# Moving a LayerNorm variance, a group of SiLUs and the last copies within a fused decoder layer

### What is the reference?

```python
def mixer(h, ...):
    proj = h @ w_in                                    # u_a, u_b, z, x/B/C, dt
    u = u_a * sigmoid(u_b)
    v = causal_dwconv(conf_buf, u, conf_dw_w, conf_dw_b)      # width 31
    mu = mean(v); vc = v - mu                          # LayerNorm over 1024 channels
    v = silu(vc * rsqrt(mean(vc * vc) + EPS) * g + b)
    xbc = silu(causal_dwconv(ssm_buf, xbc, ssm_conv_w, ssm_conv_b))   # width 4
    y, h_new = ssd_scan(xs, dt, a, bs, cs, h0, 128)    # two prompt chunks, and the sample
    y = rmsnorm_per_group((y + d_skip * xs) * silu(z))
    return concat([v, y]) @ w_out, ...

x = x + mixer(rmsnorm(x))
x = x + hier_moe(rmsnorm(x))       # 32 experts, 2 for each token
y = rmsnorm(x)                     # final norm
```

### What does the change do?

Three things move. The square of the centred v, its quarter sums and their total go from the stretch between `scan_a(0)` and z tile 7 to the stretch around `hpT` and `yo`; the square's buffer becomes the one of the transposed input (`ht`), and VectorE's reciprocal and scaling of v go behind its work for the sample's scan. The SiLUs of x/B/C are done in one go behind z tile 5 and behind the last convolution tap, with one wait on TensorE's side, and the turn through 8 banks begins three jobs earlier, at `xT`. At the end of the experts the copies of the last two experts' rows go from VectorE to ScalarE, ahead of its test for an overflow of expert slots.

```diff
@@ -105,12 +105,12 @@
     jobs += z(0) + z(1)
     jobs += [(("xtail", q), "act") for q in range(3)] + [(("xs", q), "act") for q in range(3)]
     jobs += z(2) + [(("mean4",), "act")] + z(3) + [(("mean",), "dve")] + z(4) + z(5)
-    jobs += scan_a(0) + z(6) + [(("var4",), "act")] + scan_a(1) + [(("eb", q), "act") for q in range(2)]
-    jobs += [(("var",), "act")] + z(7)
+    jobs += scan_a(0) + z(6) + scan_a(1) + [(("eb", q), "act") for q in range(2)] + z(7)
     jobs += [((kind, 0, q), "act") for kind in ("yd", "st") for q in range(2)]
     jobs += [(("xT2",), "dve"), (("bc2",), "dve"), (("ac2",), "act"), (("seg2",), "act")]
     jobs += [(("eb2", g), "act") for g in range(G)]
-    jobs += [(("hpT", q), "act") for q in range(2)] + [(("yo", q), "dve") for q in range(2)]
+    jobs += [(("hpT", q), "act") for q in range(2)] + [(("var4",), "act")] + [(("yo", q), "dve") for q in range(2)]
+    jobs += [(("var",), "act")]
     jobs += [((kind, 1, q), "dve") for kind in ("yd", "st") for q in range(2)]
     jobs += [(("yds", g), "dve") for g in range(G)]
     for b in range(NB):
@@ -131,7 +131,7 @@
 
 JOBS = bank_jobs()
 J = {name: n for n, (name, _) in enumerate(JOBS)}
-N_CONV = J[("ac", 0)]
+N_CONV = J[("xT", 0, 0)]
 OUT_JOBS = [("out", r, q) for r in range(2) for q in range(2)] + [("outs",)]
 
 
@@ -288,7 +288,7 @@
 
         h0 = [ring[:, (N_MIX + c // 4) % R, D * (c % 4):D * (c % 4) + D].rearrange("p (b n) -> p b n", b=NB)
               for c in range(NC)]
-        vsq = yt
+        vsq = ht
         rs = ra[:, 0:2 * T].rearrange("p (g t) -> p g t", g=G)
         sq = rb[:, 0:NC * T].rearrange("p (c t) -> p c t", c=NC)
 
@@ -869,12 +869,10 @@
             def scan_a(r):
                 tt = toks(r)
                 for q in range(2):
-                    pe.wait_ge(S("xact"), q + 1)
                     pt = take(pe, "xT", r, q)
                     for k in range(4):
                         ins = pe.transpose(pt[:, P * k:P * k + P], xc[:, 4 * q + k, tt], ident[:, :])
                     ins.then_inc(filled, 1)
-                pe.wait_ge(S("xact"), 3)
                 pt = take(pe, "bc", r)
                 for g in range(G):
                     pe.transpose(pt[:, P * g:P * g + P], xc[:, NC + g, tt], ident[:, :])
@@ -970,10 +968,9 @@
             z_tile(4)
             z_tile(5)
 
+            pe.wait_ge(S("xact"), 1)
             scan_a(0)
             z_tile(6)
-            pe.wait_ge(S("vsq"), 1)
-            chunk_sums("var4", [vsq[:, c, :] for c in range(NC)])
             scan_a(1)
             for q in range(2):
                 pt = take(pe, "eb", q)
@@ -983,7 +980,6 @@
                         ins = pe.matmul(pt[64 * hh:64 * hh + 64, P * k:P * k + P],
                                         bc(dta[:, 1, hd:hd + 1], [P, HD]), tri[:, :], start=True, stop=True)
                 ins.then_inc(filled, 1)
-            total("var", lnr)
             z_tile(7)
             scan_b(0)
             scan_sample()
@@ -993,6 +989,8 @@
                 for k in range(4):
                     ins = pe.transpose(pt[:, P * k:P * k + P], hp[:, 4 * q + k, :], ident[:, :])
                 ins.then_inc(filled, 1)
+            pe.wait_ge(S("vsq"), 1)
+            chunk_sums("var4", [vsq[:, c, :] for c in range(NC)])
             after_read(pe, "hpT", 1)
             for q in range(2):
                 pt = take(pe, "yo", q)
@@ -1000,6 +998,7 @@
                     ins = pe.matmul(pt[:, P * k:P * k + P], hpt[:, 4 * q + k, :], xc[:, NC + G + q, toks(1)],
                                     start=True, stop=True)
                 ins.then_inc(filled, 1)
+            total("var", lnr)
             scan_b(1)
             pe.wait_ge(S("mdone"), 3)
             for g in range(G):
@@ -1447,24 +1446,21 @@
                 .then_inc(S("xcs"), 1)
             act.wait_ge(S("xcs"), 1)
             act.activation(xc[:, :, TP:T], xc[:, :, TP:T], ACT.Silu).then_inc(S("xact_s"), 1)
+            for c in range(3, 6):
+                z_tile(c, ACT.Silu)
+            act.wait_ge(S("xconv"), XC_N)
             for q in range(3):
-                z_tile(3 + q, ACT.Silu)
-                act.wait_ge(S("xconv"), 4 * q + 4)
                 v = xc[:, 4 * q:4 * q + 4, 0:TP]
-                act.activation(v, v, ACT.Silu).then_inc(S("xact"), 1)
+                ins = act.activation(v, v, ACT.Silu)
+            ins.then_inc(S("xact"), 1)
 
             scan_a(0)
-            act.wait_ge(S("x_out"), 16 * (1 + SH))
-            act.wait_ge(S("v_mean"), 1)
-            act.activation(vsq, vv[:, :, :], ACT.Square).then_inc(S("vsq"), 1)
             z_tile(6, ACT.Copy)
-            quarters("var4", lnr)
             scan_a(1)
             for q in range(2):
                 act.activation(eb[:, 4 * q:4 * q + 4, :], c4(got(act, "eb", q)), ACT.Exp).then_inc(free["act"], 1)
-            act.activation(lnr, got(act, "var")[:, 0:T], ACT.Sqrt, scale=1.0 / D, bias=ssq[:, 7:8])\
-                .then_inc(free["act"], 1)
             z_tile(7, ACT.Copy)
+            act.wait_ge(S("x_out"), 16 * (1 + SH))
             for q in range(2):
                 act.activation(yt[:, 4 * q:4 * q + 4, toks(0)], c4(got(act, "yd", 0, q)), ACT.Copy)\
                     .then_inc(free["act"], 1)
@@ -1480,8 +1476,13 @@
                 act.activation(ebd[:, 4 * g:4 * g + 4, :],
                                got(act, "eb2", g)[:, 0:32].rearrange("p (c b) -> p c b", c=4), ACT.Exp)\
                     .then_inc(free["act"], 1)
+            act.wait_ge(S("v_mean"), 1)
+            act.activation(vsq, vv[:, :, :], ACT.Square).then_inc(S("vsq"), 1)
             for q in range(2):
                 act.activation(hpt[:, 4 * q:4 * q + 4, :], c4(got(act, "hpT", q)), ACT.Copy).then_inc(free["act"], 1)
+            quarters("var4", lnr)
+            act.activation(lnr, got(act, "var")[:, 0:T], ACT.Sqrt, scale=1.0 / D, bias=ssq[:, 7:8])\
+                .then_inc(free["act"], 1)
             after_read(act, "in", "z", 7)
             act.activation(zz[:, 6:8, :], zz[:, 6:8, :], ACT.Silu).then_inc(S("z_done"), 1)
             act.wait_ge(S("v_norm"), 1)
@@ -1554,6 +1555,20 @@
                 wait(act, S("dn_done"), 2 * i)
                 act.activation(hidt, job_bank("hidden", i)[:, :].rearrange("p (k s) -> p k s", k=4), ACT.Copy)\
                     .then_inc(S("hidt"), 1)
+            wait(act, S("added"), NE // 2 - 1)
+            act.activation(ssq[:, 6:7], ssq[:, 7:8], ACT.Sqrt)
+            rows_back(NE - 2)
+
+            def half_back(pt, q):
+                for h in range(2):
+                    ins = act.activation(yo[own_half[1], 512 * q + 256 * h:512 * q + 256 * h + 256],
+                                         pt[CAP * h:CAP * h + CAP, 0:256], ACT.Copy)
+                return ins
+
+            act.wait_ge(S("dn_half"), 1)
+            half_back(job_bank("down", NE - 1), 0).then_inc(S("yo_half"), 1)
+            act.wait_ge(S("dn_done"), NE)
+            half_back(job_bank("hidden", NE // 2 - 1), 1).then_inc(S("yo"), 1)
             over = act.value_load(mcount[0:1, 0:1], min_val=0, max_val=T)
             with act.If(over > CAP):
                 with act.Fori(0, MAXPASS - 1) as q:
@@ -1564,8 +1579,6 @@
                         act.wait_ge(S("sl_hT"), n + 1)
                         act.activation(hidt_more, b_t[:, 0:4 * CAP].rearrange("p (k s) -> p k s", k=4), ACT.Copy)\
                             .then_inc(S("sl_hidt"), 1)
-            act.activation(ssq[:, 6:7], ssq[:, 7:8], ACT.Sqrt)
-
             def square3(m, i, to):
                 act.wait_ge(S("summed"), i + 1)
                 act.activation(junk, acc[m][:, :], ACT.Square, accum_out=to).then_inc(S("sq3"), 1)
@@ -1721,10 +1734,6 @@
             scan_in(1)
             scan_mul(1)
 
-            after_read(dve, "var")
-            link(dve.reciprocal(lnr, lnr))
-            tt_(vv[:, :, :], vv[:, :, :], bc(lnr.unsqueeze(1), [P, NC, T]), ALU.mult).then_inc(S("v_norm"), 1)
-
             h8 = lambda t: t.rearrange("p (h c) -> p h c", h=8)
             pt = got(dve, "xT2")
             tt_(h8(xdt2), h8(pt[:, :]), bc(dtk2.unsqueeze(2), [P, 8, HD]), ALU.mult).then_inc(free["dve"], 1)
@@ -1738,6 +1747,10 @@
             tt_(h8(xw2), h8(xdt2), bc(dte2.unsqueeze(2), [P, 8, HD]), ALU.mult).then_inc(S("xw2"), 1)
             tt_(bm, bc(bt2.unsqueeze(1), [P, NB // 2, NS]), bc(bmask4[:, :].unsqueeze(2), [P, NB // 2, NS]), ALU.mult)\
                 .then_inc(S("bm"), 1)
+
+            after_read(dve, "var")
+            link(dve.reciprocal(lnr, lnr))
+            tt_(vv[:, :, :], vv[:, :, :], bc(lnr.unsqueeze(1), [P, NC, T]), ALU.mult).then_inc(S("v_norm"), 1)
 
             after_read(dve, "eb", 1)
             for q in range(2):
@@ -1980,23 +1993,6 @@
                         tokens(i + 1, h)
                 wait(dve, S("added"), i - 1)
                 places(i % 2, pair_tok[:, i:i + 1], pair_w[:, i:i + 1]).then_inc(S("places"), 1)
-
-            def half_back(pt, q):
-                for h in range(2):
```

(14 more changed lines are left out.)

### What does the profiler show before the change?

One profiled execution on the slowest core, in us unless ns is written; L12 is line 12 of the kernel. 1 busy time (PEld: TensorE's weight loads), 2 busy tenths in 40 slices (PEclk: granted clock), 3 DMA queues, 4 the chain that ended last, 5 costly groups with the idle time before them and its releaser, 6 DMA issues.

```text
span 808.2 us, 8774 instructions
## 1 busy us (share of the span) xinstructions
PE 772.8 (96%) x3510; PEld 368.1 (46%) x3510; DVE 273.2 (34%) x624; ACT 157.7 (20%) x310; POOL 139.2 (17%) x168
## 2 busy tenths in 40 slices
PE   3999999999999999989999999999999999899896
PEld 3777677767843334534333333333333333233332
DVE  2049999996644732511111011101110111011003
ACT  3211120235542001301111111012101210110122
POOL 2069899712002000010000000000000000000000
PEclk9999999999999999879999999999999999899999
DMA  9894300040626379999999999999999999999981
GB/s 268 305 345 169 125 20 0 1 112 15 196 82 213 129 239 398 428 371 393 430 425 425 431 424 427 428 428 425 427 428 425 427 427 429 425 424 429 429 365 67
DMA packets 51256, 249.58 MB, mean 309 GB/s; under 512 B 6966, under 2 KB 24406, under 8 KB 38655
## 3 DMA queue, kind: packets, MB, share of 16 engines
q1 hardware_dynamic: 45460, 243.41, 75.3%
q10 hardware_dynamic: 3227, 2.80, 1.2%
q0 software_dynamic: 2528, 2.79, 1.1%
HBM read 246.87 MB, written 8.61 MB: 316 GB/s over the span
## 4 chain that ended last, share of the span: by engine, by line
PE 72%; DVE 5%; issue 2%; ACT 1%; DMA 1%; DVEq 0%; POOLq 0%
PE bank L1191 28%; PE bank L1214 13%; PE bank L1057 9%; PE bank L1239 9%; PE bank L1174 2%; PE bank L1203 1%; DVE bank L1611 1%; PE bank L793 1%; PE bank L1046 1%; PE bank L1030 1%; PE bank L1021 1%; PE bank L892 1%; PE bank L1192 1%; DVE x_v_y L1611 1%; DVE region_a L1610 1%
## 5 line engine op out<-in xcount | busy, mean ns | idle before, releaser
L793 PE MATMUL bank<-region_a,ring 128*128 128x320 f32 x576 | 157.2, 433 | 0.5 <-DVE region_a L1610 0.5
L1610 DVE TENSOR_TENSOR region_a<-region_a,bank 64x512 f32<-64x512 f32 (+1 forms) x33 | 22.5, 680 | 378.8 <-ACT region_a L1537 378.8
L1192 PE MATMUL bank<-ring,zz 128*64 128x512 f32 x304 | 137.5, 607 | 0.0
L793 PEld LDWEIGHTS bank<-region_a,ring 128*128 128x128 f32 x576 | 109.0, 190 | 46.1 <-issue 1.1
L1191 PE MATMUL bank<-ring,zz 128*64 128x512 f32 x272 | 120.1, 595 | 1.5 <-issue 0.8
L1611 DVE SCALAR_TENSOR_TENSOR bank<-region_a,par,bank 128x256 f32<-128x256 f32 x232 | 91.2, 481 | 0.0
L746 POOL DMA_INDIRECT region_a<-hn_scratch,region_a x16 | 15.9, 995 | 374.8 <-PE bank L1174 359.7
L1239 PE MATMUL bank<-zz,masks 128*128 128x512 f32 (+1 forms) x192 | 77.2, 602 | 0.7 <-ACT zz L1543 0.7
L1057 PE MATMUL bank<-ring,x_v_y 128*128 128x512 f32 (+1 forms) x192 | 74.1, 605 | 1.0 <-DVE x_v_y L1610 1.0
L1537 ACT ACTIVATE region_a<-bank 64x512 f32<-64x512 f32 x32 | 18.9, 589 | 273.8 <-PE bank L1192 273.8
L1191 PEld LDWEIGHTS bank<-ring,zz 128*64 128x64 f32 x272 | 35.9, 137 | 75.5 <-issue 74.8
(11 more groups left out here) (320 smaller groups left out, 808.3 us busy)
## 6 DMA issues: line engine op xcount, KB each, us to landing
ring<-in_expert_w_up SPq DMA_DIRECT2D x19, 2048.0 KB, 26.6
ring<-in_expert_w_down SPq DMA_DIRECT2D x18, 2048.0 KB, 34.2
ring<-in_expert_w_gate SPq DMA_DIRECT2D x16, 2048.0 KB, 30.3
ring<-in_w_in SPq DMA_DIRECT2D x9, 2048.0 KB, 20.2
x_v_y<-in_expert_w_down SPq DMA_DIRECT2D x7, 2048.0 KB, 23.8
x_v_y<-in_expert_w_gate SPq DMA_DIRECT2D x5, 2048.0 KB, 33.7
ring<-in_w_out SPq DMA_DIRECT2D x4, 2048.0 KB, 8.3
xcx<-in_expert_w_gate SPq DMA_DIRECT2D x4, 2048.0 KB, 30.4
```

Source lines behind the costliest of these rows:

```text
L793: ins = pe.matmul(pt[0:m, 0:T], w[:, k, :], ht[:, k, :], start=k == 0, stop=k == KD - 1)
L1192: ins = pe.matmul(to[CAP:P, :], x[:, k, :], wu[:, FE * k:FE * k + FE], **st)
L1610: tt_ = lambda out, a, b, op: dve.tensor_tensor(out, a, b, op)
```

### What were the times without the change?

| | before |
|---|---|
| median of 3 runs | 810.02 us |
| profiled execution, its own time | 810.02 us |
| its span | 808.2 us |
| TensorE matmul busy | 772.8 us (96%) |
| VectorE busy | 273.2 us (34%) |
| ScalarE busy | 157.7 us (20%) |
| GpSimd busy | 139.2 us (17%) |
| mean granted TensorE clock | 0.979 |

### What was expected?

The prediction took TensorE to set the pace where the change acts, so it summed new TensorE waits: 810.0 + 8.6 (first state matmul) + 0.4 (end) = 819.0 us, range 815.5 to 821.5.

### Did it help?

The kernel now needs 1.2% more time.

The changed kernel took 818.73 us (median of 4 runs, 817.35 to 820.11) against 809.91 us for the kernel before (4 runs, 805.1 to 811.39); the ratio is 1.0121, with a 95% interval of 1.0092 to 1.0151. It is slower, then, by 8.8 us, which is clear of the noise. All twelve recorded runs of the changed kernel, these four among them, lie between 815.61 and 821.6 us, with a median of 819.1.

What follows compares the result with a forecast made beforehand.

Steps and rivals of the forecast that it cites:

- the main cause: VectorE's reciprocal (2.15 us) and scaling of v (2.83) precede its scan reads; first state copy ends near 232.2, not 223.75.
- the SiLUs: Before the first transposes: three SiLUs after the last convolution tap; segment matmuls slip about 2.0 us, +0.2 at eighth z tile.
- the end: At the kernel's end: ScalarE copies the last rows, overflow test ahead of its final squares; estimated +0.4 us.
- the variance: Around hpT and yo: late square, root, reciprocal and scaling hold the first state matmul until about 232.3; +8.6 us there.
- the claim that nothing is given back: Behind the first state matmul: TensorE-bound work recovers none of the +8.6 us.

### Why was the prediction right in total, and where its terms missed?

The prediction was 819.0 us (815.5 to 821.5) and 818.73 was measured. The direction and the main cause held; of its three steps the SiLUs and the end were sized too small and the variance too large, and the claim that nothing is given back did not hold. That the sum came within 0.3 us is luck: errors of 1 to 3 us cancelled. Measured on the way, the late SiLUs cost 2.9 to 4.3 us, the late variance 5.6, of which 4.85 are the place of VectorE's reciprocal and scaling, and the end 2.5.

**The main cause: VectorE does the reciprocal and the scaling of v ahead of its reads of `yo`, `yd`, `st`, `yds` and the first state copy.** The prediction put it so, with 2.15 + 2.83 us in the way, and it holds. In the changed kernel VectorE reads `yo` at 227.55, when the scaling is done, though TensorE had finished `yo` at 221.5; VectorE stood idle until the root came, at 222.62, and then did its 5 us. TensorE stands still 1.77 us for a bank, and the second half of the first state product waits until 233.77, where before both halves ran from 223.67 to 224.86. With the late variance kept, and the reciprocal and the eight pieces of the scaling moved into the gaps between VectorE's later state copies, the output projection starts 4.85 us earlier than in a kernel that is otherwise the same up to there, and the kernel takes 812.98 us, where the changed one took 818.73. With the variance put back altogether, and the SiLUs late, it takes 813.16. (The times were not taken together, so the shares are read from the 4.85 and the distances.) With the SiLUs put back, and the variance late, the projection starts 5.62 us later behind the sixth z tile than in the kernel before. So of about 5.6 us that the late variance costs, some 4.9 are the place of VectorE's 5 us of work; before, that work lay from 204 to 209, where VectorE had nothing else to do. The Trainium skill's page "PSUM — Partial Sum Buffer", section "Engine vs sequencer instructions", calls the queues of ScalarE, VectorE and GpSimd strict FIFO; the trace agrees, as the read of `yo`, whose input was there at 221.5, began 6 us later, behind the scaling.

**The late SiLUs: the step was too small, because the clock was left out.** The prediction let the first segment matmuls slip 2.0 us and the leaving variance matmuls repay that, to +0.2 us at the eighth z tile. Measured, they slip 188.01 - 184.79 = 3.2 us, and the z tile 204.43 - 202.08 = 2.35 us. The wait itself came as forecast (4.0 us, to 184.69), but behind it TensorE ran at a granted clock of 0.50, that is 1.2 GHz, from 184.6 to 188.4, and eight transposes took 1.97 us instead of 1.04. With the SiLUs put back, the wait, the slow transposes and 4.26 us of the way to the projection are gone, and the kernel takes 816.32 us. With the variance put back and the SiLUs late, the projection starts 2.90 us late: about the forecast 2.0 and the 0.93 of the slow transposes. The 1.4 us between 4.26 and 2.90 lie in how soon the clock came back: the segment matmuls took 4.94 us in the profile after and 3.82 in the three other profiles with the same wait. The Trainium skill's page "TensorE: Matmul & The Clock Gate", section "What's actually happening", names the same two levels and says that idleness brings the lower one; the trace agrees, with 0.50 of full speed behind a wait of 4.0 us.

**The variance: the term was a little too large.** The prediction had 8.6 us in all at the first state matmul and does not split them; without its 2.0 of the SiLUs it leaves 8.6 - 2.0 = 6.6 for the variance. Measured with the SiLUs put back it costs 5.6. Part of the difference is VectorE's reads behind the scaling, for which the prediction had 6.6 us up to the end of the first state copy: in the changed kernel they took 6.2, from 227.55 to 233.7. The rest stays open. Two of the prediction's own sums are off by 0.2 us: 225.8 + 6.6 is 232.4 and not 232.2, and 2.0 less 1.3 and 0.7 is nothing and not 0.2.

**The end: the cause was wrong and the size too small.** The prediction gave 0.4 us for the overflow test, which now stands ahead of the final squares; no row stood behind that figure. Measured are 13.67 - 11.14 = 2.53 us, and they are two table loads of 1.28 us. The lone square root, which loads the table, stood behind the test's branch before and stands ahead of it now; behind the branch the table is loaded anew, first for the squares and then again for the roots, on ScalarE's way to the end. With the test moved ahead of the root, and the copies still on ScalarE, both loads are gone, the end part takes 11.11 us and the kernel 815.74; so the test itself costs nothing that these runs show. The Trainium skill's page "ScalarE activation tables: per-element evaluation and per-set limits", section "Table sets in the compiler and the runtime", says that table loads are placed per block; the profiles agree, as the squares behind the test come with two loads where the root stands ahead of the test, and with none where it stands behind it.

**What was given back.** The prediction said that the work behind gives nothing back. The projection starts 9.83 us later in the profiled execution after (250.20 against 240.37), the last experts' combining matmuls 6.57 us (803.63 against 797.06). Of these 3.3 us, 1.1 are gone by the first transposes of gathered rows (357.35 against 348.60). They lie in TensorE's clock during the choice of experts: six matmuls there took 0.92 us instead of 1.52, and the two behind them 1.13 instead of 2.08 (granted clock 1.00 from 352.1 to 353.9 after, 0.50 from 341.3 to 344.8 before). With the SiLUs put back they took the longer times too (1.50 and 2.08); whether the change or the chance of an execution decides that is not shown. The other 2.2 us go within the experts, where the DMA engines are full in both kernels (share 1.00 to 1.01 from 380 us on) and TensorE's pauses ahead of the expert matmuls come at other places in each execution. From those transposes to the last combining matmuls it is 448.46 us before, 446.28 after, and 445.5 to 446.5 in the four profiles with a part put back or placed otherwise. So it is the profile before that is long there, and its execution as a whole was: 810.02 us, 1.65 above the median of 23 later runs of the same kernel, which spread over 7.7 us. The three parts measured on the way (8.5 to 9.9 us up to the projection, and 2.5 at the end) add up to 11.0 to 12.4; less the 1.1 that is 9.9 to 11.3. The medians differ by 8.8 us beside the runs taken with the changed kernel, and by 818.73 - 808.37 = 10.4 beside the later ones.

### What carries over to other kernels?

Work that is moved later on an engine off the critical path takes its place in that engine's fixed order: count what of that engine's reads now stands behind it, and whether those reads hand back the banks that the busy engine needs. Here 5 us of VectorE's work, and the wait for their input, cost about 4.9 us, and the same work in pieces between later reads cost nearly none. A new wait on the busiest engine can cost more than its length over the waits that it replaces: here about 2 us more of waiting became 2.9 to 4.3, with the matmuls behind it at half the clock. And a table loaded ahead of time helped here only what stood on the same side of a branch.

### What had not been expected

A branch that is not taken (none of its instructions is in the profile) costs ScalarE two table loads of 1.28 us, while the load ahead of it (at 792.45 us) hides in a wait. Two profiles with the same program up to there differ by 1.4 us on the way to the output projection, only by when TensorE's clock rose again after the same 4.0 us wait. And the late variance itself, with its 1.50 us wait for the square left in, cost TensorE no more than 63.24 - 62.51 = 0.7 us once VectorE's work was out of the way.

The clock fell a second time in two of the three profiles in which VectorE's scaling stood ahead of its reads. With the overflow test first, the granted clock was 0.52 from 230 to 232 us and the first state product took 2.56 us instead of 1.20; in the profile after it stayed at 1.00 behind the same 1.8 us wait. It cost nothing further on: the transposes behind that product start 52.66 us behind the read of the sixth z tile, and 54.06 in the profile after, which is the 1.4 us that were there long before.
